# Split roots for head norms, and the delta rule's step sizes made beside the second block's projections

## The chip, the cores and the metric

One core of a Trainium2 chip runs the whole program. The metric is device time in microseconds of one execution; several runs are given by their median.

## What is computed

The reference sends 512 tokens of width 1024 through three blocks. The change touches the norms over heads in all three, and how the second block's mixer makes the inputs of its gated delta rule:

```
q = x * rsqrt(sum(x * x) + EPS)                # l2_norm, per head; k likewise
g = -exp(a_log) * softplus(a + dt_bias)        # a, b: 4 + 4 columns of the projection
beta = sigmoid(b)
gc = cumsum(g)                                 # in each chunk of 128 tokens
decay = exp(gc[i] - gc[j])                     # for i >= j
o = gated_delta_rule(q, k, v, g, beta)
o = o * rsqrt(mean(o * o) + EPS) * o_norm_w * silu(z)
```

Of the same form as the last line are the norm of the first block's four gated heads (with a sigmoid gate) and that of the third block's eight retention heads.

## The kernel before

Activations lie transposed: 128 features on the partitions, 512 tokens on the free axis, so a block of 128 features is a tile of 128x512. Matrix products of full weight are made as three fp32r products of rounded halves: VectorE rounds the weights (CAST) and takes the rest (`Parts.rest`, L75), ScalarE or VectorE does so for the activations. Each part of the program is a block of its own with one stream of instructions for each engine and semaphores between them; the engines meet at a block's end.

`project_and_gate` (L1586) is one such block. `projections` (L664) runs 24 units there, n = 0 to 23, each 24 products of 128x512 into one PSUM bank of four. TensorE waits for the split weights of unit n and for the bank (L708 to L716), and then calls `pe_beside(n)` for what is put between units. VectorE splits the weights of unit n + 1 into one of two buffers once unit n - 1 is done, and then calls `dve_out(n)`. ScalarE waits for the unit and calls `act_out(n)`. SyncE fetches weights into a ring of four as they are split. Units 0 to 7 feed the spatial gating (ScalarE Gelu, a norm, 16 transposes behind unit 6); units 8 to 19 are q, k and v, for which `ShortConv` (L1456) has ScalarE copy the bank (L1469), VectorE run four taps (L1476, L1480) and ScalarE apply Silu (L1471); units 20 to 23 are the gate z. Behind units 19 to 22 TensorE mixes tokens (L1639, 16 records each).

`delta_steps` (L1729) is the next block: TensorE makes the eight columns a and b from the fp32 tile `h` (L1758); VectorE runs the softplus series on 128x16 tiles, each step waiting for the one before (L1824 to L1839); TensorE turns g to rows (L1764), and VectorE makes the cumulative sums in a high and a low part (L1848 to L1863). ScalarE squares the eight heads of q and k (L1776). Then `delta_products` (L1870) makes key and query products.

`HeadRows` (L1328) does the norm over heads in four places, here and in `hgrn_and_conv` (L1243), `head_norm` of the delta rule and `head_norm` of the retention: TensorE sums each head's squares into one row (`sum`, L1359), ScalarE takes the root (L1364), VectorE inverts it (L1369), and TensorE spreads each row over 128 partitions by an fp32 product with a selector (`spread_to`, L1373). An fp32 product of 512 columns shows as two records. VectorE then multiplies by spread root, gain and gate: L1311 and L1314 in the first block, L1413 and L1417 in `head_norm`, L1843 in `delta_steps`.

## Time and profile before

| | |
|---|---|
| median of 3 runs | 4001.98 us (4001.32 to 4007.59) |
| the profiled execution | 4003.19 us |
| its span, first to last instruction | 4001.6 us |
| PE busy in the span | 3678.8 us (92%) |
| DVE busy | 2587.2 us (65%) |
| ACT busy | 1144.2 us (29%) |
| POOL busy | 338.2 us (8%) |

PE is TensorE, PEld its weight loads, DVE VectorE, ACT ScalarE, POOL GpSimd, SP SyncE. Shares are means over many stages, so the rows below are taken from single stretches, in us from the span's start. PEclk is the granted TensorE clock, where 1.00 is 2.4 GHz and 0.50 is 1.2 GHz. A timeline row has start, duration, engine, line, operation, output and inputs, and in brackets the idle time before it and what ended that.

### The profile page before, as it was taken

The numbers are of one execution on the slowest core, as the hardware profiler recorded it, in microseconds if no ns is written. First come the engines' busy times: TensorE is split into PE (matmuls) and PEld (weight loads), VectorE is DVE, ScalarE is ACT, GpSimd is POOL, SyncE is SP. The second block draws the span as 40 slices with busy tenths as digits, with TensorE's granted clock in tenths as the row PEclk, the third lists the DMA queues.
The fourth block names the chain that finished last, engine by engine and source line by source line (L and its number), as shares of the span: only waits on it lengthen the run. The fifth ranks groups of instructions, "written<-read, shape, count | busy, mean of one in ns | idle before, by whom it ended". The sixth has DMA issues, their size and how long they took to land. (4 is left out here: it accounts for less than half of the span.)

```text
span 4001.6 us, 49800 instructions
## 1 busy us (share of the span) xinstructions
PE 3678.8 (92%) x18769; PEld 3150.9 (79%) x18769; DVE 2587.2 (65%) x4184; ACT 1144.2 (29%) x1967; POOL 338.2 (8%) x281
## 2 busy tenths in 40 slices
PE   8999988799988997989999979999979989789998
PEld 7877655588766685789999979999957939667776
DVE  4546567644556665378999868888866547655544
ACT  1100223211013231133578853333332113502200
POOL 0000001000000020003212222222200000000000
PEclk9999999899989888999999999999989989899999
DMA  4324310233342001248889889999923211023232
GB/s 153 95 99 167 96 29 18 91 95 94 137 148 68 28 1 49 67 137 285 290 304 321 308 320 343 354 352 352 329 93 92 64 33 53 1 84 89 79 110 79
DMA packets 201101, 591.10 MB, mean 148 GB/s; under 512 B 23360, under 2 KB 81600, under 8 KB 198976
## 3 DMA queue, kind: packets, MB, share of 16 engines
q1 hardware_dynamic: 164048, 454.34, 34.6%
q0 software_dynamic: 36864, 134.23, 9.2%
q8 instruction: 119, 1.95, 0.2%
q14 instruction: 70, 0.57, 0.0%
HBM read 536.07 MB, written 52.43 MB: 147 GB/s over the span
## 5 line engine op out<-in xcount | busy, mean ns | idle before, releaser
L75 DVE TENSOR_TENSOR w_lo<-w_ring,w_hi 128x1024 fp32r<-128x1024 f32 (+1 forms) x336 | 424.6, 1264 | 11.6
L618 DVE CAST w_hi<-w_ring 128x1024 fp32r<-128x1024 f32 (+1 forms) x272 | 194.2, 714 | 353.4 <-PE banks L572 333.8
L572 PE MATMUL banks<-x_hi,w_hi 128*128 128x512 f32 x896 | 355.3, 397 | 29.0 <-DVE x_lo L75 29.0
L2547 PE MATMUL up_ps<-h_hi,u_hi 128*128 128x384 f32 x1024 | 351.0, 343 | 18.1 <-DVE u_lo L75 17.9
L2855 PE MATMUL out_ps<-w_hi,v_hi 128*128 128x384 f32 x1024 | 342.9, 335 | 18.3 <-DVE w_lo L75 18.3
L572 PE MATMUL banks<-x_lo,w_hi 128*128 128x512 f32 x896 | 354.0, 395 | 0.0
L572 PE MATMUL banks<-x_hi,w_lo 128*128 128x512 f32 x896 | 353.7, 395 | 0.0
L2547 PE MATMUL up_ps<-h_lo,u_hi 128*128 128x384 f32 x1024 | 344.3, 336 | 0.0
L2547 PE MATMUL up_ps<-h_hi,u_lo 128*128 128x384 f32 x1024 | 343.9, 336 | 0.0
L2855 PE MATMUL out_ps<-w_lo,v_hi 128*128 128x384 f32 x1024 | 342.6, 335 | 0.0
L2855 PE MATMUL out_ps<-w_hi,v_lo 128*128 128x384 f32 x1024 | 342.6, 335 | 0.0
L572 PE MATMUL banks<-hidden_hi,w_hi 128*128 128x512 f32 x608 | 240.3, 395 | 20.1 <-DVE w_lo L75 20.1
L572 PE MATMUL banks<-hidden_hi,w_lo 128*128 128x512 f32 x608 | 239.0, 393 | 0.0
L572 PE MATMUL banks<-hidden_lo,w_hi 128*128 128x512 f32 x608 | 239.0, 393 | 0.0
L2869 ACT ACTIVATE v_hi<-expert_tiles 128x1024 fp32r<-128x1024 f32 x128 | 135.9, 1062 | 333.0 <-PE out_ps L2855 326.2
L572 PEld LDWEIGHTS banks<-x_hi,w_hi 128*128 128x128 f32 x896 | 169.3, 189 | 73.7 <-issue 19.5
L75 DVE TENSOR_TENSOR v_lo<-expert_tiles,v_hi 128x1024 fp32r<-128x1024 f32 x128 | 156.8, 1225 | 97.0 <-ACT v_hi L2869 96.9
L2547 PEld LDWEIGHTS up_ps<-h_hi,u_hi 128*128 128x128 f32 x1024 | 194.0, 189 | 20.8 <-DVE u_lo L75 20.6
L2360 POOL DMA_INDIRECT gathered<-peer_u_rows,expert_ids x128 | 149.7, 1170 | 716.6 <-DVE gathered L2367 386.3
L2855 PEld LDWEIGHTS out_ps<-w_hi,v_hi 128*128 128x128 f32 x1024 | 192.7, 188 | 19.2 <-DVE v_lo L75 19.2
L572 PEld LDWEIGHTS banks<-x_hi,w_lo 128*128 128x128 f32 x896 | 169.4, 189 | 38.9
L572 PEld LDWEIGHTS banks<-x_lo,w_hi 128*128 128x128 f32 x896 | 169.5, 189 | 37.6
(597 smaller groups left out, 7896.4 us busy)
## 6 DMA issues: line engine op xcount, KB each, us to landing
expert_tiles<-peer_u SPq DMA_DIRECT2D x128, 512.0 KB
expert_tiles<-peer_v SPq DMA_DIRECT2D x128, 512.0 KB
w_ring<-w_in SPq DMA_DIRECT2D x104, 512.0 KB, 3.7
w_ring<-ffn_up SPq DMA_DIRECT2D x88, 512.0 KB, 3.6
w_ring<-w_ff SPq DMA_DIRECT2D x64, 512.0 KB, 3.8
ada_ring<-w_ada SPq DMA_DIRECT2D x48, 512.0 KB, 6.2
peer_acts<-act_ring SPq DMA_DIRECT2D x128, 192.0 KB
peer_gates<-staging SPq DMA_DIRECT2D x12, 2048.0 KB, 11.2
```

The lines of the kernel that those rows point to most:

```text
L75: return nc.vector.tensor_tensor(self.lo[at], value, self.hi[at].bitcast(F32), ALU.subtract)
L572: last = nc.tensor.matmul(banks[:, j, s, 0:n], a[:, u % 2, k, :], b[:, g * kg + k, x_from + c:x_from + c + n], start=(g == 0 and k == 0 an ...
L618: nc.vector.tensor_copy(w_parts.hi[:, u % 2], ring[:, u % slots]).then_inc(hi_ready, 1)
L2360: return self.p.nc.gpsimd.indirect_dma_start(self.ring[:, u, :], None, table, bass.IndirectOffsetOnAxis(ap=self.ids[:, j:j + 1], axis=0)) \
L2547: last = nc.tensor.matmul(up_ps[:, n % 3, 0:DENSE], a[:, n % 2, k, :], b[:, k, P:T], start=(k == 0 and part_ == 0), stop=(k == DB - 1 and ...
L2855: last = nc.tensor.matmul(out_ps[:, b, P:T], a[:, n % 2, b * P:b * P + P], r[:, n % 2, :], start=(n == 0 and part == 0), stop=(n == NKEYS ...
L2869: nc.scalar.activation(v.hi[:, n % 2, :], slot(n), ACT.Copy).then_inc(v_hi_ready, 1)
```

## The change

Head norms without a `room` now split the inverted root into two fp32r parts on VectorE and spread it by two fp32r products; gain and gate are multiplied ahead of the root. The block `delta_steps` is gone. A class `DeltaSteps` has its work in pieces, called with the unit's number n from `pe_beside`, `act_out` and `dve_out` of `project_and_gate`; the columns a and b come from 24 split products, and its norm keeps a `room`, so that its roots are not split. Its tiles lie in `h` and in the place of v. The projections have three PSUM banks in place of four, and `side` five.

```diff
-            norm_rows = HeadRows(p, c2, H, RMS_EPS, 1.0 / P, kd[0:H, 1, 0:H * P + T])
+            norm_rows = HeadRows(p, c2, H, RMS_EPS, 1.0 / P)
...
+                for h in range(H):
+                    sl = slice(h * T, h * T + T)
+                    dve.wait_ge(sq_ready, h + 1)
+                    nc.vector.scalar_tensor_tensor(out=gate[:, sl], in0=o_ps[:, h, :], scalar=norm_g[:, h:h + 1],
+                                                   in1=gate[:, sl], op0=ALU.mult, op1=ALU.mult).then_inc(gated, 1)
                 norm_rows.invert(dve)
+                dve.wait_ge(gated, H)
                 for h in range(H):
                     sl = slice(h * T, h * T + T)
                     dve.wait_ge(norm_rows.spread, h + 1)
-                    nc.vector.tensor_tensor(gate[:, sl], gate[:, sl], kv_ps[:, h % 3].rearrange("p a t -> p (a t)"), ALU.mult) \
-                        .then_inc(gated, 1)
-                    dve.wait_ge(gated, h + 1)
-                    nc.vector.scalar_tensor_tensor(out=mix[:, h, :], in0=o_ps[:, h, :], scalar=norm_g[:, h:h + 1],
-                                                   in1=gate[:, sl], op0=ALU.mult, op1=ALU.mult).then_inc(scaled, 1)
+                    nc.vector.tensor_tensor(mix[:, h, :], gate[:, sl], kv_ps[:, h % 3].rearrange("p a t -> p (a t)"), ALU.mult) \
+                        .then_inc(scaled, 1)
...
+    def __init__(self, p, ctx, nb, eps, scale, room=None, sums=None):
         self.p, self.nb, self.eps, self.scale = p, nb, eps, scale
         self.strip = p.sb(ctx, "strip", [P, 2 * nb - 1])
-        room = p.sb(ctx, "head_rows", [nb, nb * P + T])[:] if room is None else room
-        self.sel, self.root = room[:, 0:nb * P].rearrange("a (b m) -> a b m", b=nb), room[:, nb * P:nb * P + T]
+        self.split = room is None
+        if self.split:
+            self.sel = p.sb(ctx, "sel", [nb, nb, P], F32R)[:]
+            self.root = p.sb(ctx, "head_root", [nb, T])[:]
+            self.parts = Parts(p, ctx, "head_root", [nb, T])
+        else:
+            self.sel, self.root = room[:, 0:nb * P].rearrange("a (b m) -> a b m", b=nb), room[:, nb * P:nb * P + T]
...
     def invert(self, dve):
         dve.wait_ge(self.rooted, 1)
-        self.p.nc.vector.reciprocal(self.root, self.root).then_inc(self.inverted, 1)
+        nc = self.p.nc
+        nc.vector.reciprocal(self.root, self.root).then_inc(self.inverted, 1)
+        if self.split:
+            dve.wait_ge(self.inverted, 1)
+            nc.vector.tensor_copy(self.parts.hi[:], self.root).then_inc(self.rounded, 1)
+            dve.wait_ge(self.rounded, 1)
+            self.parts.rest(nc, (slice(None),), self.root).then_inc(self.apart, 1)
 
     def spread_to(self, pe, b, bank):
-        pe.wait_ge(self.inverted, 1)
-        self.p.nc.tensor.matmul(bank, self.sel[:, b, :], self.root, start=True, stop=True).then_inc(self.spread, 1)
+        nc = self.p.nc
+        if self.split:
+            pe.wait_ge(self.apart, 1)
+            nc.tensor.matmul(bank, self.sel[:, b, :], self.parts.hi[:], start=True, stop=False)
+            nc.tensor.matmul(bank, self.sel[:, b, :], self.parts.lo[:], start=False, stop=True).then_inc(self.spread, 1)
+        else:
+            pe.wait_ge(self.inverted, 1)
+            nc.tensor.matmul(bank, self.sel[:, b, :], self.root, start=True, stop=True).then_inc(self.spread, 1)
...
             norm_.prepare(dve)
+            for b in range(nb):
+                dve.wait_ge(sq_ready, b + 1)
+                nc.vector.scalar_tensor_tensor(out=o[:, b, :], in0=o[:, b, :], scalar=gain[:, b:b + 1], in1=gate[:, b, :],
+                                               op0=ALU.mult, op1=ALU.mult).then_inc(gated, 1)
             norm_.invert(dve)
-            for b in range(nb + 1):
-                if b < nb:
-                    dve.wait_ge(norm_.spread, b + 1)
-                    nc.vector.scalar_tensor_tensor(out=o[:, b, :], in0=o[:, b, :], scalar=gain[:, b:b + 1], in1=banks[:, b % 4, :],
-                                                   op0=ALU.mult, op1=ALU.mult).then_inc(scaled, 1)
-                if b:
-                    dve.wait_ge(scaled, b)
-                    nc.vector.tensor_tensor(dst[:, b - 1, :], o[:, b - 1, :], gate[:, b - 1, :], ALU.mult).then_inc(gated, 1)
             dve.wait_ge(gated, nb)
+            for b in range(nb):
+                dve.wait_ge(norm_.spread, b + 1)
+                nc.vector.tensor_tensor(dst[:, b, :], o[:, b, :], banks[:, b % 4, :], ALU.mult).then_inc(scaled, 1)
+            dve.wait_ge(scaled, nb)
...
-        nc.scalar.activation(self.dst[:, n, :], self.acc[:, j, :], ACT.Silu).then_inc(bank_free, 1)
+        nc.scalar.activation(self.dst[:, n, :], self.acc[:, j, :], ACT.Silu).then_inc(self.placed, 1)
+        act.wait_ge(self.placed, n + 1)
+        act.sem_inc(bank_free, 1)
...
+        steps = DeltaSteps(p, ctx, h, qkv, small, w_ab)
...
-        side = p.ps(ctx, "side", [P, 4, T])
+        side = p.ps(ctx, "side", [P, 5, T])
+        steps.place(ctx, uv[:, 4:8, :], (side[:, 2, :], side[:, 3, :], side[:, 4, :]))
...
+            steps.tensor(pe, n)
             if n in range(Z[0] - 1, Z[3]):
                 b = n - Z[0] + 1
                 pe.wait_ge(rows_taken, 4)
-                if b >= 2:
-                    pe.wait_ge(biased, 2 * (b - 1))
                 for j in range(2):
+                    if b:
+                        pe.wait_ge(biased, 2 * (b - 1) + j + 1)
                     for c in range(NC):
-                        last = nc.tensor.matmul(side[:, 2 * (b % 2) + j, c * P:c * P + P], v_rows[:, c, b, :], wT[:, 2 * b + j, :],
+                        last = nc.tensor.matmul(side[:, j, c * P:c * P + P], v_rows[:, c, b, :], wT[:, 2 * b + j, :],
...
+            if n == V[0]:
+                act.wait_ge(landed, 16 * len(tables))
+            steps.scalar(act, n)
...
+            if n == QKV[0]:
+                dve.wait_ge(rows_taken, 4)
+            steps.vector(dve, n)
...
-        projections(p, h_parts, d["w_in2"], [(0, T)] * 24, 4, act_out, dve_out, normed_tokens, {}, pe_beside=pe_beside)
...
+        projections(p, h_parts, d["w_in2"], [(0, T)] * 24, 3, act_out, dve_out, normed_tokens, {}, pe_beside=pe_beside)
...
+        self.squares = (self.square_room, room[:, 3, :])
+        self.norm = HeadRows(p, ctx, 2 * H, RMS_EPS, 1.0, room[0:2 * H, 0:3, :].rearrange("p a t -> p (a t)"), banks[2][0:2 * H, :])
...
+    def spread_heads(self, n):
+        return {18: (0, 1, 2), 19: (3, 4, 5), 20: (6, 7)}.get(n, ())
+
+    def tensor(self, pe, n):
+        nc, H, bank = self.p.nc, HEADS2, self.bank
+        if n == 1:
+            pe.wait_ge(self.w_ready, 2)
+            for k in range(DB):
+                for part, (a, b) in enumerate(self.parts.products(self.h_parts)):
+                    last = nc.tensor.matmul(bank[0:2 * H, :], a[:, k, :], b[:, k, :],
+                                            start=(k == 0 and part == 0), stop=(k == DB - 1 and part == 2))
+            last.then_inc(self.projected, 1)
+        if n == 3:
+            pe.wait_ge(self.raw_taken, 1)
+            for c in range(NC):
+                last = nc.tensor.transpose(bank[:, c * 2 * H:(c + 1) * 2 * H], self.raw[:, c * P:c * P + P],
+                                           self.p.ident[0:2 * H, 0:2 * H])
+            last.then_inc(self.logits_ready, 1)
+        if n == 6:
+            pe.wait_ge(self.g_ready, 1)
+            pe.wait_ge(self.beta_ready, 1)
+            for c in range(NC):
+                last = nc.tensor.transpose(bank[0:H, c * P:c * P + P], self.g[:, c, :], self.p.ident)
+            last.then_inc(self.rows_turned, 1)
+        b = n - self.FIRST_HEAD - 1
+        if 0 <= b < 2 * H:
+            if b == 0:
+                pe.wait_ge(self.row_taken, 1)
+            pe.wait_ge(self.sq_ready, b + 1)
+            self.norm.sum(pe, b, self.squares[b % 2])
+        for b in self.spread_heads(n):
+            if b >= 3:
+                pe.wait_ge(self.scaled, b - 2)
+            self.norm.spread_to(pe, b, self.banks[b % 3])
+
+    def scalar(self, act, n):
+        nc, H, bank = self.p.nc, HEADS2, self.bank
+        if n == 0:
+            nc.scalar.activation(self.parts.hi[:], self.w_ab[:], ACT.Copy).then_inc(self.w_ready, 1)
+            nc.scalar.activation(self.small[:, 0, :], self.small[:, 0, :], ACT.Exp).then_inc(self.a_ready, 1)
+        if n == 2:
+            act.wait_ge(self.projected, 1)
+            nc.scalar.activation(self.raw, bank[0:2 * H, :], ACT.Copy).then_inc(self.raw_taken, 1)
+        if n == 4:
+            act.wait_ge(self.neg_ready, 1)
+            nc.scalar.activation(self.u, self.u, ACT.Exp).then_inc(self.exp_ready, 1)
+            nc.scalar.activation(self.beta[:], self.logits()[:, :, H:], ACT.Sigmoid).then_inc(self.beta_ready, 1)
+        if n == 7:
+            act.wait_ge(self.rows_turned, 1)
+            nc.scalar.activation(self.g_row, bank[0:H, :], ACT.Copy).then_inc(self.row_taken, 1)
+        b = n - self.FIRST_HEAD
+        if 0 <= b < 2 * H:
+            if b >= 2:
+                act.wait_ge(self.norm.summed, b - 1)
+            nc.scalar.activation(self.squares[b % 2], self.qkv[:, b, :], ACT.Square).then_inc(self.sq_ready, 1)
+        if n == 15:
+            act.wait_ge(self.sides_set, 9)
+            act.wait_ge(self.sums_ready, 2)
+            nc.scalar.activation(self.left[32:32 + H, :], self.right[0:H, :], ACT.Copy).then_inc(self.copied, 1)
+            nc.scalar.activation(self.left[96:96 + H, :], self.lo, ACT.Copy).then_inc(self.copied, 1)
+            nc.scalar.activation(self.right[64:64 + H, :], self.lo, ACT.Copy).then_inc(self.copied, 1)
+        if n == 17:
+            self.norm.take_root(act)
+        if n == 20:
+            act.wait_ge(self.ends_ready, 2)
+            nc.scalar.activation(self.grown, self.grown, ACT.Exp).then_inc(self.end_exp, 1)
+            nc.scalar.activation(self.decayed, self.decayed, ACT.Exp).then_inc(self.end_exp, 1)
+        if n == 23:
+            act.wait_ge(self.copied, 3)
+            act.wait_ge(self.end_exp, 2)
...
+        if n == 1:
+            dve.wait_ge(self.w_ready, 1)
+            self.parts.rest(nc, (slice(None),), self.w_ab[:]).then_inc(self.w_ready, 1)
+            nc.vector.memset(keep, 1.0).then_inc(self.sides_set, 1)
+            nc.vector.memset(left, 0.0).then_inc(self.sides_set, 1)
...
+        if n == 4:
+            dve.wait_ge(self.logits_ready, 1)
+            then(nc.vector.tensor_tensor(pre, self.logits()[:, :, 0:H], over(self.small[:, 1, :].unsqueeze(1), [P, NC, H]), ALU.add))
+            nc.vector.scalar_tensor_tensor(out=u, in0=pre, scalar=-1.0, in1=pre, op0=ALU.mult, op1=ALU.min).then_inc(self.neg_ready, 1)
+        if n == 6:
+            dve.wait_ge(self.exp_ready, 1)
+            then(nc.vector.tensor_scalar(z, u, 2.0, None, ALU.add))
+            then(nc.vector.reciprocal(s, z))
...
+            dve.wait_ge(self.a_ready, 1)
+            nc.vector.scalar_tensor_tensor(out=self.g, in0=self.dt, scalar=-1.0, in1=over(self.small[:, 0, :].unsqueeze(1), [P, NC, H]),
+                                           op0=ALU.mult, op1=ALU.mult).then_inc(self.g_ready, 1)
+        if n == 8:
+            self.norm.prepare(dve)
+            dve.wait_ge(self.row_taken, 1)
+            dve.wait_ge(self.sides_set, 9)
+            then(nc.vector.tensor_tensor_scan(hi, keep, g_row, 0.0, ALU.mult, ALU.add))
+            dve.sem_inc(self.sums_ready, 1)
+        if n == 9:
+            then(nc.vector.memset(prev[:, 0:1], 0.0))
+            then(nc.vector.tensor_tensor(prev[:, 1:], hi[:, 0:T - 1], keep[:, 1:], ALU.mult))
+            then(nc.vector.tensor_tensor(lo, hi, prev, ALU.subtract))
+        if n == 10:
+            then(nc.vector.tensor_tensor(err, hi, lo, ALU.subtract))
...
+        if n == 14:
+            then(nc.vector.tensor_tensor_scan(lo, keep, err, 0.0, ALU.mult, ALU.add))
+            dve.sem_inc(self.sums_ready, 1)
+        if n == 15:
+            nc.vector.tensor_tensor(self.grown, hi, lo, ALU.add).then_inc(self.ends_ready, 1)
...
+        if n == 18:
+            nc.vector.tensor_tensor(self.decayed, err, g_row, ALU.add).then_inc(self.ends_ready, 1)
+            self.norm.invert(dve)
+        for b in self.spread_heads(n - 1):
+            dve.wait_ge(self.norm.spread, b + 1)
+            nc.vector.scalar_tensor_tensor(out=self.qkv[:, b, :], in0=self.qkv[:, b, :], scalar=float(P) ** -0.5 if b < H else 1.0,
+                                           in1=self.banks[b % 3], op0=ALU.mult, op1=ALU.mult).then_inc(self.scaled, 1)
+        if n == 23:
+            dve.wait_ge(self.scaled, 2 * H)
+            dve.wait_ge(self.step, self.n)
...
-                delta_steps(p, h, w_ab, small, qkv, beta, left, right, head_mask, grown, decayed)
...
-def delta_steps(p, h, w_ab, small, qkv, beta, left, right, head_mask, grown, decayed):
```

Units 11 to 13, 16 and 17 have one VectorE step each of the old sequence; units 2 and 3 have memsets. `DeltaSteps.__init__` and `place` only name tiles and semaphores. At the end `delta_rule` calls `delta_products` at once.

## Rows read from the trace of the kernel before

**Rows 1.** Windows: stretch, us, busy by engine (PE to POOL), PEclk, DMA share, GB/s

```profile
1264.00:1326.00 62.00, 62.00 (x264) 48.80 (x263) 47.52 (x62) 16.29 (x26) 0.00 (x0) 1.00 0.29 85
...
1362.50:1404.70 42.20, 33.79 (x100) 17.33 (x100) 25.29 (x53) 14.21 (x22) 0.00 (x0) 0.66 0.00 1
```

**Rows 2.** Waits between 1362.5 and 1404.7: us in total, times, longest us

```profile
PEld spread L1373 <- DVE head_rows L1369: 8.1, 1, 8.1
```

**Rows 3.** Timeline, units 18 and 19 of the second block's projections

```profile
1326.26 0.40 PE L716 MATMUL banks<-h_hi,w_hi 128*128 128x512 f32 x1
...
1327.09 0.49 DVE L1476 TENSOR_SCALAR acc<-raw,conv_w 128x512 f32<-128x512 f32 x1 [1.00 <-ACT raw L1469]
...
1329.97 0.63 ACT L1471 ACTIVATE qkv<-acc 128x512 f32<-128x512 f32 x1 [2.91 <-DVE acc L1480]
...
1330.57 1.23 DVE L75 TENSOR_TENSOR w_lo<-w_ring,w_hi 128x1024 fp32r<-128x1024 f32 x1
...
1331.87 1.95 PE L1639 MATMUL side<-wT,v_rows 128*128 128x128 f32 x16
```

**Rows 4.** Waits between 1264 and 1326, units 8 to 18

```profile
PEld banks L716 <- DVE w_lo L75: 1.9, 9, 0.3
```

**Rows 5.** Timeline, the first product behind the stage of steps

```profile
1404.74 2.04 PE L1903 MATMUL kk_ps<-qkv 128*128 128x128 f32 x8 [1.25 <-PEq L1737]
```

**Rows 6.** Windows around three places where PE's clock fell or rose

```profile
681.80:686.00 4.20, 0.00 (x0) 0.02 (x1) 3.34 (x1) 0.68 (x1) 0.00 (x0) 1.00 0.00 0
...
686.00:687.00 1.00, 0.99 (x2) 0.46 (x3) 0.00 (x0) 0.00 (x0) 0.00 (x0) 0.93 0.00 0
...
687.00:692.00 5.00, 5.00 (x7) 1.67 (x5) 4.17 (x6) 0.00 (x0) 0.00 (x0) 0.50 0.00 0
...
1376.50:1382.00 5.50, 5.50 (x17) 1.07 (x14) 2.17 (x7) 1.87 (x2) 0.00 (x0) 1.00 0.00 0
...
1404.70:1410.00 5.30, 5.26 (x25) 5.29 (x26) 0.16 (x1) 1.34 (x2) 0.00 (x0) 0.50 0.00 0
...
1542.50:1547.00 4.50, 4.45 (x11) 3.56 (x12) 4.12 (x7) 0.00 (x0) 0.00 (x0) 0.50 0.47 154
```

**Rows 7.** Timeline, PE in the stage of steps

```profile
1379.07 0.60 PE L1764 MATMUL row_ps<-consts,g 128*4 128x128 f32 x4
...
1379.60 2.74 PE L1359 MATMUL sums<-sq,strip 128*8 128x512 f32 x6
```

**Rows 8.** Timeline, DVE in the stage of steps

```profile
1373.94 0.17 DVE L1828 TENSOR_SCALAR z<-u 128x16 f32<-128x16 f32 x1 [0.38 <-ACT small L1779]
...
1377.16 0.17 DVE L1839 SCALAR_TENSOR_TENSOR g<-dt,small 128x16 f32<-128x16 f32 x1
...
1382.51 0.68 DVE L1852 TENSOR_TENSOR lo<-right,grown 4x512 f32<-4x512 f32 x1
```

**Rows 9.** Timeline, ACT behind unit 4

```profile
1243.71 1.28 ACT L1654 ACT_TABLE_LOAD   x1 [2.89 <-PE side L1623]
...
1245.01 0.69 ACT L1654 ACTIVATE v_rstd<-side,v_eps 128x512 f32<-128x512 f32 x1
```

**Rows 10.** Timeline, DVE in the three head norms

```profile
682.52 3.34 DVE L1369 RECIPROCAL kd<-kd 4x512 f32<-4x512 f32 x1 [8.62 <-ACT kd L1364]
...
693.10 0.75 DVE L1314 SCALAR_TENSOR_TENSOR mix<-o_ps,cols,proj 128x512 f32<-128x512 f32 x1
...
1519.38 0.41 DVE L1350 COPY head_rows<-consts 4x512 f32<-4x512 f32 x1
...
1525.59 3.34 DVE L1369 RECIPROCAL head_rows<-head_rows 4x512 f32<-4x512 f32 x1 [5.80 <-ACT head_rows L1364]
...
1535.96 1.28 DVE L1417 TENSOR_TENSOR mix<-o,mix 128x512 f32<-128x512 f32 x2
...
3273.41 3.34 DVE L1369 RECIPROCAL head_rows<-head_rows 8x512 f32<-8x512 f32 x1 [10.61 <-ACT head_rows L1364]
...
3290.80 1.28 DVE L1417 TENSOR_TENSOR mix<-qT,mix 128x512 f32<-128x512 f32 x2
```

More of the change, by code:

```diff
@@ L1328 @@
 class HeadRows:
-    def __init__(self, p, ctx, nb, eps, scale, room=None):
+    def __init__(self, p, ctx, nb, eps, scale, room=None, sums=None):
         self.p, self.nb, self.eps, self.scale = p, nb, eps, scale
         self.strip = p.sb(ctx, "strip", [P, 2 * nb - 1])
-        room = p.sb(ctx, "head_rows", [nb, nb * P + T])[:] if room is None else room
-        self.sel, self.root = room[:, 0:nb * P].rearrange("a (b m) -> a b m", b=nb), room[:, nb * P:nb * P + T]
+        self.split = room is None
[5 more added lines that the diff above has]
+            self.sel, self.root = room[:, 0:nb * P].rearrange("a (b m) -> a b m", b=nb), room[:, nb * P:nb * P + T]
         self.eps_col = p.sb(ctx, "eps_col", [nb, 2])
-        self.sums = p.ps(ctx, "sums", [nb, T])
-        self.prepared, self.summed, self.rooted, self.inverted, self.spread = p.sems(
-            ctx, "prepared", "summed", "rooted", "inverted", "spread")
+        self.sums = p.ps(ctx, "sums", [nb, T])[:] if sums is None else sums
+        self.prepared, self.summed, self.rooted, self.inverted, self.rounded, self.apart, self.spread = p.sems(
+            ctx, "prepared", "summed", "rooted", "inverted", "rounded", "apart", "spread")
     def prepare(self, dve):
@@ L1363, in take_root @@
         act.wait_ge(self.summed, self.nb)
-        self.p.nc.scalar.activation(self.root, self.sums[:], ACT.Sqrt, bias=self.eps_col[:, 0:1], scale=self.scale) \
+        self.p.nc.scalar.activation(self.root, self.sums, ACT.Sqrt, bias=self.eps_col[:, 0:1], scale=self.scale) \
             .then_inc(self.rooted, 1)
@@ L1579, in mixer2, with project_and_gate @@
         landed, = p.sems(ctx, "tables_landed")
[L1580 removed]
+        steps = DeltaSteps(p, ctx, h, qkv, small, w_ab)
+        project_and_gate(p, x, h, mix, qkv, z, ln3, gain, shift, gm_norm, sum3, causal, conv_w, landed, steps,
                          ((causal[:], d["causal"]), (masks[:], d["level_masks"]), (w_ab[:], d["w_ab"]), (conv_w[:], d["conv_w2"]),
                           (small[:].rearrange("p a h -> p (a h)"), d["delta_small"].rearrange("a h -> (a h)").partition_broadcast(P))))
[L1583 to L1586 removed]
+        delta_rule(p, steps, masks, causal, qkv, z, mix[:, 4:8, :], o_norm)
+def project_and_gate(p, x, h, mix, qkv, z, ln3, gain, shift, gm_norm, sum3, causal, conv_w, landed, steps, mixer_tables):
     nc, d = p.nc, p.dram
@@ L1595, in project_and_gate @@
         h_parts = Parts(p, ctx, "h", [P, DB, T])
+        steps.prepare(h_parts)
         uv = p.sb(ctx, "uv", [P, 8, T])
@@ L1685, in dve_out @@
                     out = mix[rows, b, :].rearrange("p (c t) -> p c t", t=P)
-                    nc.vector.tensor_tensor(out, side[rows, 2 * (b % 2) + j, :].rearrange("p (c t) -> p c t", t=P),
+                    nc.vector.tensor_tensor(out, side[rows, j, :].rearrange("p (c t) -> p c t", t=P),
                                             over(bs[rows, b:b + 1, :], [64, NC, P]), ALU.add).then_inc(biased, 1)
@@ L1703, in delta_rule @@
+def delta_rule(p, steps, masks, causal, qkv, z, dst, o_norm):
     H = HEADS2
     with ExitStack() as ctx:
-        beta = p.sb(ctx, "beta", [P, NC, H])
+        beta, left, right, head_mask = steps.beta, steps.left, steps.right, steps.head_mask
+        grown, decayed = steps.grown, steps.decayed
         col = p.sb(ctx, "col", [P, 2, NC, H])
```

211 lines of the change are left out of this document (71 added, 140 removed).

## The prediction

> **What bounds the kernel now.** Times are us. I first read busy time by stage, the stretches that the change touches [rows 1]. In the second block's run of projections (units 8 to 18 lie in 1264 to 1326) PE is busy for all 62.00, at the full clock, 2.4 GHz: 264 products, 0.235 each, so a unit of 24 is 5.64. DVE is busy there for 47.52 and ACT for 16.29. In the stage behind it, the delta rule's steps, PE works 33.8 of 42.2 at a mean granted clock of 0.66, and neither DVE (25.3) nor ACT (14.2) fills it: a chain. The waits of that stage [rows 2] show its largest link: 8.1 for the reciprocal of the roots. So 42.2 of mostly serial work could lie beside a run in which DVE and ACT have room; but PE has none there, and whatever PE takes along is paid in full.
>
> How much room DVE has, the timeline tells [rows 3]: unit 18 ends at 1326.26, DVE idles 1.00 for ACT's copy, convolves from 1327.09, and the split of the next weights ends at 1331.80, 5.54 behind the unit's end. DVE keeps pace with a unit of 5.64 by a hair: in this stretch PE waited nine times for those weights, 1.9 together [rows 4]. Any work for DVE beyond the 1.00 costs, unless PE's unit grows too.
>
> **What goes.** The stage of steps runs from 1362.5 to the first product of the next stage at 1404.74 [rows 1, 5]: 42.2 go, with one boundary between blocks. The next stage now starts behind products at full speed. Before, its first 5.30 ran at 1.2 GHz, PE busy 5.26 with 25 records [rows 6]; ACT waits for these, so half of it, 2.6, goes too. Bounds 0 and 2.6; I take 2.6, since unit 23 runs at the full clock up to one boundary earlier.
>
> **What the run of projections gains, on PE.**
> - Behind unit 1: the step sizes' logits, 24 products of 512 columns, 5.64 (before, 64 small ones).
> - Behind units 3 and 6: four transposes each, at 0.60 as in the old row [rows 7], 1.2. Behind unit 6 PE also waits for the softplus chain: on DVE from 1373.94 to 1377.33, 3.4 [rows 8], begun behind the split of unit 7's weights, while PE has unit 6 and 16 transposes. I estimate 0.5 left over; bounds 0 and 3.4.
> - Behind units 9 to 16: a sum of squares each. Six records took 2.74 [rows 7], two make a head: 8 x 0.91 = 7.3.
> - Behind unit 18: PE waits for the inverted roots. ACT ends unit 17's Silu 4.34 behind the unit (1329.97 + 0.63 against 1326.26) [rows 3]; then the table of Sqrt, 1.28, and the root, 0.69 [rows 9]: 6.3 or so, 0.7 after unit 18 has ended at 5.64. The reciprocal takes 3.34 [rows 10], with hand-overs: stall 4.3. Queued behind the wait on PE are the spreads and unit 19; behind the root on ACT the copy of unit 18, 0.6 late; behind the reciprocal on DVE that unit's conv and the split for unit 20, for which PE, itself late, does not wait.
> - Three heads are then spread by the old fp32 products (this norm has a room, so its roots are not split). After an idle stretch of 4.20 the first two records took 0.99 and the clock then stood at 0.50 [rows 6]: 1.0 for the first head, 2 x 1.7 for the others, 4.4.
> - Unit 19 then begins at 1.2 GHz. In the nearest start of a run PE stood at 0.50 for 4.5 [rows 6], which loses half: 2.2. Bounds 0 and 4.5.
> - Behind units 19 and 20, three and two heads more, without a wait before them: 5 x 0.91 = 4.5.
>
> Sum: 5.6 + 1.2 + 0.5 + 7.3 + 4.3 + 4.4 + 2.2 + 4.5 = 30.0.
>
> **What I cost at nothing, and what hides it.** DVE's single steps, one in most units from 9 to 17, at 0.68 each [rows 8], sit ahead of the conv, in the 1.00 of idle; where a sum of squares makes PE's unit 6.55, there is 0.91 more, which also hides unit 9's two (1.4) and unit 14's scan. If that cover fails, 7.5 is due. The memsets and the 0.4 of unit 4 lie in units that have no conv. Squares, copies and two Exp go to ACT, busy a quarter of the run. ACT's new wait for the tables behind unit 0 and DVE's for the turned rows behind unit 8 have only work behind them that is due a unit later. Three projection banks for four: a bank is due again two units later, and ACT frees it within one, though the conv's release now waits for its Silu to land. The token mixer's products wait for each bias singly, which DVE does within the next unit. No DMA is added or moved past another; SP's fetches follow the weight splits as before, and POOL has no part.
>
> **The three head norms** (first block, four heads; delta rule, four; retention, eight). The gate and gain products leave the end and go ahead of the root, where DVE idles anyway. Added on the path behind the reciprocal: rounding 4x512, 0.41 by the nearest copy, and the rest, 0.68 [rows 8, 10], with hand-overs 1.15. The spread falls from two fp32 records a head to two fp32r products. None of four or eight rows is in the trace: at 1.2 GHz a 512-column product is 0.41 (11 in 4.45) [rows 6], at 2.4 GHz 0.235, and not faster than fp32 would be 0.86. I take half clock, as the old spreads had it: 0.86 a head, then one DVE product of 0.69 behind the last. Hand-overs, 0.15 and 0.24, are those of the old spreads. From the reciprocal's end to the last product it was 8.0, 8.3 and 15.3 [rows 10]; it becomes 1.15 + 0.15 + 0.86 + 0.24 + 3 x 0.86 + 0.69 = 5.7 for four heads and 9.1 for eight. Gain 2.3 + 2.6 + 6.2 = 11.1; at the full clock DVE's 0.72 a head would set it, 14.
>
> **Sum.** 42.2 + 2.6 + 11.1 - 30.0 = 25.9 less. The profiled execution took 4003.2 (span 4001.6 and 1.6 around it), so 3977; it stands 1.2 over the median 4002.0, which becomes **3976**. Its own range: +9 if the stall and the clock cost their worst, -8 if head norms and unit 19 get the full clock: 3968 to 3985.
>
> **Rivals.**
> 1. The clock does not fall in the gap behind unit 18: spreads 2.7 for 4.4, unit 19 loses nothing, and the short norms get it too: 3.9 + 2.8 less, **3969**. Against it: after 4.20 idle it did fall [rows 6].
> 2. DVE paces the run: its 7.5 are not hidden, **3983**. For it: the 1.9 of waits [rows 4]. Against it: the 0.91 that each sum gives.
> 3. The other side: the clock stays at 1.2 GHz from the gap to the run's end, because short spreads follow behind units 19 and 20. Place: units 19 to 23, five times 5.64 more (2.2 of it counted), five heads 4.0 more, the mixer's 16 records behind four units, 1.95 each [rows 3], 7.8 more: +38, **4014**. It decides once half speed lasts for 52 beyond what I count (26 / 0.5), some four of these five units. Against it: dense runs came back to 1.00 after 4.5, and sums of eight columns ran at 1.00 [rows 6]. If it ends after two units, the time is within 0.2%.
> 4. The split doesn't do what it says: fp32r with few rows as slow as fp32. Then the norms gain nothing and pay the 1.15 less the shorter tail, **3989**.
> 5. A switch of ACT's table takes longer than its load. In this trace a load of 1.28 at 1243.71 is followed by its activation at 1245.01, so 1.30 in all [rows 9]; the sum stands on that. The Trainium skill, ScalarE: Activation LUTs, section What ACT_TABLE_LOAD costs, puts every switch at about 2.66, with a drain beside the load. By that rule the root behind unit 17 would be 1.4 later, and the time **3977.4**; the trace does not show the drain.
>
> **How the numbers follow.** Forecast 0.61, rival 1 0.16, rival 2 0.09, rival 3 0.04 and 0.03 for its short form, rival 4 0.04, rival 5 0.03. What a measurement here tells from no change is about 0.2%, 8. Faster: all but rival 3, 0.93; the same 0.03; slower 0.04. The range takes in the forecast's own, rivals 1, 2 and 5 with the bounds of the unknown prices on either side: 3964 to 3988.
>
> **What would show it.** Right: no stage of steps between the last unit and the first product of keys; units 9 to 16 at 6.5; one stall of PE of 4.3 behind unit 18 with the clock at 0.50 after it; spreads of the short norms at 0.86 a head. Wrong: waits of PE for split weights in units 10 to 17 (rival 2), a clock of 0.50 in units 21 to 23 (rival 3), spreads at 1.7 (rival 4), or a wait longer than 1 behind any other unit.

## The result, and the profile after

The changed kernel took 3994.19 us (median of 7 runs, 3985.18 to 3998.93), the kernel before 4002.32 beside it: a ratio of 0.9973 [0.9961, 0.9984]; the ratio is one of means, with its 95% interval, and the medians are 8.1 apart. It is faster, by 0.27% and not by the 0.65% forecast, and the time lies above the range. The profiled execution of after spans 3992.0, against 4001.6 before; outside its span lie 2.2, against 1.6.

The windows of after over the run of projections (us of the stretch, busy time and count by engine from PE to POOL, PEclk, DMA share, GB/s):

```profile
1264.00:1326.00 62.00, 62.00 (x251) 44.28 (x250) 46.36 (x65) 20.49 (x33) 0.00 (x0) 1.00 0.26 77
...
1338.00:1350.00 12.00, 7.74 (x13) 3.40 (x12) 10.71 (x12) 3.87 (x5) 0.00 (x0) 0.70 0.15 44
1350.00:1360.00 10.00, 10.00 (x35) 6.70 (x35) 2.91 (x5) 0.74 (x2) 0.00 (x0) 0.84 0.01 2
1360.00:1372.00 12.00, 12.00 (x55) 9.32 (x54) 9.76 (x14) 4.23 (x6) 0.00 (x0) 0.86 0.00 0
1372.00:1380.00 8.00, 8.00 (x45) 6.87 (x44) 4.47 (x7) 1.17 (x2) 0.00 (x0) 1.00 0.01 2
```

The first line answers to the first of [rows 1]: PE is as full as before, and DVE, which has the step sizes' work now, is no busier than before (46.36 for 47.52), though the units are longer and fewer of them fall into the stretch. The stage of steps is gone: the first product of keys, 1404.74 in [rows 5], comes right behind the run, and its row, read from the timeline, is

```profile
1393.11 1.13 PE L1987 MATMUL kk_ps<-qkv 128*128 128x128 f32 x8 [0.94 <-PEq L670]
```

It takes 1.13 where it took 2.04: this stage does begin at the full clock. A part of what was paid for it stands in the second to fourth window, whose clock is 0.70, 0.84 and 0.86. The timeline of after, from unit 18's last rows on, shows why:

```profile
1336.78 0.63 ACT L1491 ACTIVATE qkv<-acc 128x512 f32<-128x512 f32 x1 [2.99 <-DVE acc L1502]
...
1337.51 1.28 ACT L1372 ACT_TABLE_LOAD   x1
...
1338.26 0.40 PE L716 MATMUL banks<-h_hi,w_lo 128*128 128x512 f32 x1
...
1338.81 0.68 ACT L1372 ACTIVATE uv<-side,eps_col 8x512 f32<-8x512 f32 x1
...
1339.52 3.34 DVE L1378 RECIPROCAL uv<-uv 8x512 f32<-8x512 f32 x1 [0.32 <-ACT uv L1372]
...
1342.92 5.48 PE L1393 MATMUL side<-uv 8*128 8x512 f32 x6 [4.26 <-DVE uv L1378]
...
1348.33 0.80 PE L716 MATMUL banks<-h_hi,w_hi 128*128 128x512 f32 x1
...
1356.24 2.84 PE L1393 MATMUL side<-uv 8*128 8x512 f32 x6
...
1359.01 2.97 PE L1665 MATMUL side<-wT,v_rows 128*128 128x128 f32 x16
```

Silu, table, root and reciprocal follow each other, and PE stands for 4.26 behind unit 18. Then six records (three heads) take 5.48 at 1.2 GHz; the same six behind unit 19 take 2.84 at 2.4 GHz. A sum of squares in a unit looks like this in the same view:

```profile
1286.12 0.40 PE L716 MATMUL banks<-h_hi,w_lo 128*128 128x512 f32 x1
1286.45 1.02 PE L1367 MATMUL side<-uv,strip 128*8 128x512 f32 x2
1287.40 0.50 PE L716 MATMUL banks<-h_hi,w_hi 128*128 128x512 f32 x1
1287.74 0.40 PE L716 MATMUL banks<-h_lo,w_hi 128*128 128x512 f32 x1
```

Two projections in a row are 0.23 apart; here the sum starts 0.33 behind the one ahead of it, and the projection behind it 0.95 after it and 0.34 before the next. So a sum costs 1.17, not 0.91: its two records and the passage in and out.

The head norms, in DVE's timeline of after (delta rule, then retention), answer to [rows 10]:

```profile
1514.91 3.34 DVE L1378 RECIPROCAL head_root<-head_root 4x512 f32<-4x512 f32 x1 [4.52 <-ACT head_root L1372]
1518.29 0.41 DVE L1381 CAST head_root_hi<-head_root 4x512 fp32r<-4x512 f32 x1
1518.74 0.68 DVE L75 TENSOR_TENSOR head_root_lo<-head_root,head_root_hi 4x512 fp32r<-4x512 f32 x1
...
1523.29 0.69 DVE L1437 TENSOR_TENSOR mix<-o,spread 128x512 f32<-128x512 f32 x1 [0.17 <-PE spread L1390]
...
3267.24 3.34 DVE L1378 RECIPROCAL head_root<-head_root 8x512 f32<-8x512 f32 x1 [4.05 <-ACT head_root L1372]
...
3279.03 0.69 DVE L1437 TENSOR_TENSOR mix<-qT,spread 128x512 f32<-128x512 f32 x1 [0.17 <-PE spread L1390]
```

From the end of the reciprocal to the last product it is 5.7 and 9.1, as forecast. But in the delta rule's norm the sums ahead of the root took longer, as PE's timelines show, the first row of after and the one row of before (eight records each), and two heads' spreads behind:

```profile
1507.68 6.49 PE L1367 MATMUL sums<-sq,strip 128*4 128x512 f32 x8 [3.15 <-ACT sq L1413]
1519.47 0.79 PE L1389 MATMUL spread<-head_root_hi,sel 4*128 4x512 f32 x1 [5.31 <-DVE head_root_lo L75]
1520.07 0.62 PE L1390 MATMUL spread<-head_root_lo,sel 4*128 4x512 f32 x1
1520.49 0.62 PE L1389 MATMUL spread<-head_root_hi,sel 4*128 4x512 f32 x1
1520.92 0.62 PE L1390 MATMUL spread<-head_root_lo,sel 4*128 4x512 f32 x1
```

```profile
1521.24 3.60 PE L1359 MATMUL sums<-sq,strip 128*4 128x512 f32 x8 [3.14 <-ACT sq L1393]
```

**Where the time went, stage by stage.** Each figure is the distance from the first start of one instruction to the first start of another in a profile's timeline, read to a tenth, so that a figure can be off by 0.1; the run of projections goes to the start of the last of its `h_hi`, `w_hi` products. "Again" columns are second profiles of the same two kernels; the other kernels are those of the experiments.

| stage | before | before again | after | after again | norms only | steps only | late | steps late |
|---|---|---|---|---|---|---|---|---|
| run of projections | 152.5 | 152.4 | 185.7 | 185.7 | 152.4 | 185.7 | 175.1 | 175.2 |
| then to the first key product | 43.9 | 44.0 | 1.8 | 1.8 | 43.9 | 1.8 | 1.8 | 1.8 |
| key products, to the inverse | 19.2 | 19.1 | 17.3 | 17.3 | 19.2 | 17.3 | 17.3 | 17.2 |
| first block's head norm | 28.8 | 28.8 | 26.6 | 26.6 | 26.6 | 28.9 | 26.6 | 28.8 |
| delta rule's norm, to the routing scores | 178.8 | 178.8 | 179.3 | 179.2 | 175.9 | 182.7 | 176.9 | 180.2 |
| retention's head norm | 39.1 | 40.5 | 34.1 | 34.0 | 34.2 | 39.0 | 34.1 | 39.0 |
| experts up | 656.2 | 658.0 | 659.1 | 656.9 | 656.9 | 656.3 | 658.9 | 655.6 |
| experts down | 566.5 | 565.4 | 570.5 | 566.5 | 565.7 | 570.1 | 566.5 | 567.1 |
| state space stage | 193.7 | 196.5 | 196.3 | 196.4 | 196.5 | 197.3 | 196.2 | 193.7 |
| all others | 2122.9 | 2119.6 | 2121.3 | 2119.7 | 2121.6 | 2122.2 | 2121.0 | 2123.3 |
| span | 4001.6 | 4003.1 | 3992.0 | 3984.1 | 3992.9 | 4001.3 | 3974.4 | 3981.9 |

The first six lines are what the change touches: 462.3 before, 444.8 after, 17.5 less. The other lines, whose code is the same, took 7.9 more in the first profile of after and 0.2 more in its second.

### The profile page after: what moved, and what is told of

Its sections match the earlier page's. It is cut to its first block and busy times, and to the rows that moved or that the text cites. A ratio compares the mean times of both kernels' runs of the same rounds, so it can differ in the third digit from the quotient of the medians.

```text
span 3992.0 us, 49755 instructions
## 1 busy us (share of the span) xinstructions
PE 3670.5 (92%) x18733; PEld 3149.6 (79%) x18733; DVE 2590.0 (65%) x4191; ACT 1149.9 (29%) x1974; POOL 335.7 (8%) x281
## 5 line engine op out<-in xcount | busy, mean ns | idle before, releaser
L75 DVE TENSOR_TENSOR w_lo<-w_ring,w_hi 128x1024 fp32r<-128x1024 f32 (+1 forms) x336 | 424.5, 1263 | 11.6
L572 PE MATMUL banks<-x_hi,w_hi 128*128 128x512 f32 x896 | 355.5, 397 | 28.9 <-DVE x_lo L75 28.8
L2631 PE MATMUL up_ps<-h_hi,u_hi 128*128 128x384 f32 x1024 | 351.8, 344 | 19.1 <-DVE u_lo L75 19.1
```

Of the source, the lines that this page charges most:

```text
L75: return nc.vector.tensor_tensor(self.lo[at], value, self.hi[at].bitcast(F32), ALU.subtract)
L572: last = nc.tensor.matmul(banks[:, j, s, 0:n], a[:, u % 2, k, :], b[:, g * kg + k, x_from + c:x_from + c + n], start=(g == 0 and k == 0 an ...
L2631: last = nc.tensor.matmul(up_ps[:, n % 3, 0:DENSE], a[:, n % 2, k, :], b[:, k, P:T], start=(k == 0 and part_ == 0), stop=(k == DB - 1 and ...
```

## Experiments

My theory was that each move did what it says, that the stall behind unit 18 with the low clock behind it was the dearest new cost, and that the rest of the miss was the clock falling in other pauses, by other amounts, in stages with the same code. Against it stood: the new arrangement of banks and memory slows work elsewhere, the split roots don't gain, or the stall is paid in some other place whatever one does.

**The two kernels again.** The changed kernel without an edit, twice, and the kernel before without an edit.

> The changed kernel once more, nothing edited. Theory A: the stages that the change does not touch took 9.8 us longer in the profiled execution after than in that before (3567.8 against 3558.0) by chance, because TensorE's clock fell at other stalls there; then their sum differs from 3567.8 by 3 us or more in this execution or the next ones, while the touched stages stay within 3 us (hgrn norm 26.3, mixer 357.7, retention norm 24.2). Theory B: the change itself slows the untouched stages (tiles at other places, other DMA moments); then their sum is within 2 us of 3567.8 here and in every kernel that has the change.

> The changed kernel once more, unedited, beside the kernel before on the same chip. Theory A (the clock falls in other stalls, and by other amounts, from one execution to the next, the median being some 14 to 17 below the kernel before): median 3985 to 3991, and its single times spread over 4 or more. Theory B (the first comparison's 3994 is what the kernel takes, and the second one's 3986 was chance): median 3992 to 3996.

> The kernel before, nothing edited, for a second profile of its stages. The third block's state-space part behind its projections took 193.7 us in the first profile, and 196.2 to 197.3 in all five others so far. Theory A (the granted clock falls or not at stalls, by the moment): that stage reads between 193.7 and 197, with 41 us at 1.2 GHz where it reads 193.7 and some 48 where it reads 196.3; the two stages of the experts differ from 656.2 and 566.5 by up to 4. Theory B (the change slows these stages): 193.7, 656.2 and 566.5 again, within 1.

The changed kernel took 3986.47 (3986.23 to 3990.58, 5 runs) against 4003.7, a ratio of 0.9960 [0.9947, 0.9974], and 3989.38 (3982.29 to 3992.07, 5 runs) against 4001.74, 0.9959 [0.9945, 0.9973]. Over the 17 runs of the three comparisons its median is 3989.4, from 3982.3 to 3998.9. The kernel before, looked at again, spans 4003.1. In the three comparisons the medians gain 8.1, 17.2 and 12.4, so 3994 is on the high side of what the kernel takes; the windows of the experts' second stage show one such difference, first in after, then in after again (same columns as above):

```profile
2370.00:2940.50 570.50, 547.70 (x3096) 541.02 (x3097) 448.66 (x539) 200.88 (x277) 129.53 (x125) 0.98 0.92 328
```

```profile
2366.70:2933.20 566.50, 546.26 (x3096) 539.58 (x3096) 448.80 (x539) 201.02 (x277) 131.30 (x125) 0.98 0.93 331
```

The counts of PE, DVE, ACT and POOL are the same, or within one; 4.0 differ. Of the granted clock's record, 27.8 of the first stretch are at 1.2 GHz and 20.4 of the second; half of the difference is 3.7, most of the 4.0. The state space stage, where before stands out with 193.7, took 196.5 in before again: it isn't slowed by the change, the first profile of before was short there.

**The parts alone.** Split roots alone (the stage of steps stays, its norm unsplit), and the move of the steps alone (the head norms as before).

```diff
 norms only:
-        steps = DeltaSteps(p, ctx, h, qkv, small, w_ab)
...
+        delta_rule(p, h, w_ab, small, masks, causal, qkv, z, mix[:, 4:8, :], o_norm)
 steps only, in HeadRows.spread_to:
-            nc.tensor.matmul(bank, self.sel[:, b, :], self.parts.hi[:], start=True, stop=False)
-            nc.tensor.matmul(bank, self.sel[:, b, :], self.parts.lo[:], start=False, stop=True).then_inc(self.spread, 1)
+        self.p.nc.tensor.matmul(bank, self.sel[:, b, :], self.root, start=True, stop=True).then_inc(self.spread, 1)
```

> Only the head norms are changed (split roots, gain and gate ahead of the root); the block of the delta rule's steps stays, its roots unsplit. Forecast's terms: 2.3 us less in the first block's norm, 2.6 in the delta rule's, 6.2 in the retention's, 11 in all, about 3991. Theory A: the delta rule's norm gains its 2.6 us only where the sums of squares run at the full clock; the time is 3989 to 3995. Theory B, if the norms' tiles are the cause: the untouched stages are 8 to 10 us longer again, and the time is within 3 us of before.

> Only the delta rule's steps are moved beside the projections; the head norms are as before. From the profile after: 9.0 us less from the start of the projections to the first product of keys, 2.0 more in the stage behind it, 11 in all, about 3991. Theory A: 3989 to 3995, and the run of projections is 33 us longer than before, as after. Theory B, if the moved steps are the cause: untouched stages 8 to 10 us longer, time within 3 us of before.

Norms alone: 3994.5 (3989.72 to 3998.58, 11 runs) against 4003.7, 0.9976 [0.9967, 0.9985]. Steps alone: 4000.94 (3990.49 to 4005.63, 11 runs), 0.9989 [0.9980, 0.9998]. The norms give most of what they were counted at, 9.2 of 11.1. The steps give 2.8, where 42.2 + 2.6 - 30.0 = 14.8 was forecast. That also fails the 11 that was expected of it, and its time is within 3 of before, as the rival there had it. In the table they lose it in two places: the run of projections costs 33.2, and the delta rule's norm, which steps alone leaves in its old form, takes 182.7 against 178.8. In norms alone the same stretch takes 175.9, 2.9 less, as forecast. Its sums are the row to look at in PE's timeline of norms only:

```profile
1519.19 3.60 PE L1367 MATMUL sums<-sq,strip 128*4 128x512 f32 x8 [3.14 <-ACT sq L1413]
```

The same eight records behind the same pause of 3.1 take 3.60 here and 6.49 in after. In steps only, which has no split, they take 6.49 too. So the 2.6 was earned by the split and eaten by the clock.

The rival, that the moved steps slow the stages with the same code, is answered by the sums of the table's last four lines: 3547.2, 3539.5, 3545.9, 3542.6 and 3539.7 with the moved steps (after, after again, steps only, late, steps late), 3539.3, 3539.5 and 3540.7 without them. They are not 8 to 10 longer each time; with the moved steps they vary more. A slowing of a few us in the mean is not excluded, since the medians gain 8.1, 17.2 and 12.4 where the touched stages are 17.5 shorter.

**The spreads a unit later.** The roots of the first three heads are spread behind unit 19 in place of 18, the others behind 20 and 21; once on the changed kernel, once on steps alone.

```diff
-        return {18: (0, 1, 2), 19: (3, 4, 5), 20: (6, 7)}.get(n, ())
+        return {19: (0, 1, 2), 20: (3, 4, 5), 21: (6, 7)}.get(n, ())
```

> The changed kernel with the spreads of the key and query norms each one unit later: behind units 19, 20 and 21 instead of 18, 19 and 20. If the stall behind unit 18 is the wait for the inverted roots, it is gone: 4.3 us of waiting, 1.8 of spreads at 1.2 GHz and 2 to 3 of units 19 and 20 at 1.2 GHz, so the run of projections takes 178 us instead of 186 and the time is 7 to 8 us below the changed kernel. Rival: the short spreads pull the clock down by themselves, so that only the wait of 4.3 us goes and the clock still falls between units 19 and 22.

> Only the move of the step sizes, without the split roots, and with the spreads of roots behind units 19 to 21. Steps alone took 185.7 in the run of projections and 182.7 in the delta rule's norm stretch. Theory A (the stall behind unit 18 and the clock that falls there cost 10.6, and nothing of this hangs on the split roots): the run takes 175 to 176, the norm stretch 178 to 183, the median is 10 to 13 below that of steps alone, so 3988 to 3991. Theory B (the stall is paid again elsewhere when the split roots are not there): the median stays within 5 of the 4001 of steps alone.

On the changed kernel: 3976.92 (3974.03 to 3979.39, 5 runs) against 4003.7, 0.9934 [0.9920, 0.9947]. On steps alone: 3984.93 (3982.57 to 3989.84, 5 runs) against 4001.74, 0.9956 [0.9943, 0.9970], more than expected: besides the run, its state space stage is 3.6 shorter than in steps only and the delta rule's norm 2.5. In both kernels the run of projections takes 10.5 less, where some 8 was expected of the first. Late is faster than both kernels of the case. The windows of late over it:

```profile
1332.00:1338.00 6.00, 6.00 (x27) 4.68 (x25) 4.70 (x8) 2.28 (x3) 0.00 (x0) 1.00 0.31 89
1338.00:1350.00 12.00, 11.99 (x54) 8.63 (x54) 11.43 (x14) 4.29 (x7) 0.00 (x0) 1.00 0.16 45
1350.00:1360.00 10.00, 10.00 (x47) 7.03 (x46) 9.77 (x15) 4.56 (x6) 0.00 (x0) 1.00 0.00 0
1360.00:1372.00 12.00, 12.00 (x57) 9.02 (x56) 8.42 (x12) 0.60 (x1) 0.00 (x0) 1.00 0.00 1
```

No stall is left and the clock is 1.00 throughout, though all eight spreads are there: it was the pause that brought the clock down, not the short products. The second fall of after, behind unit 19, has no pause of PE just ahead of it (10.00 busy of 10.00 in the window from 1350); it is absent in late too, but how the first fall leads to it is not shown. In late the root ends as in after, and the reciprocal (1338.97 to 1342.31) ends 1.5 before the spreads (1343.80) start.

**Fewer banks alone.** The kernel before with three projection banks for four and a five-bank side buffer.

```diff
-        side = p.ps(ctx, "side", [P, 4, T])
+        side = p.ps(ctx, "side", [P, 5, T])
...
-        projections(p, h_parts, d["w_in2"], [(0, T)] * 24, 4, act_out, dve_out, normed_tokens, {}, pe_beside=pe_beside)
+        projections(p, h_parts, d["w_in2"], [(0, T)] * 24, 3, act_out, dve_out, normed_tokens, {}, pe_beside=pe_beside)
```

> The kernel before with three banks for the second block's projections and five side banks, as after, and nothing else of the change. A unit of 24 products took 5.62 us before and 5.49 after. If the place of the banks sets this, a unit takes 5.49 here and the run of projections 149 us instead of 152.5; if the weights' or activations' places in SBUF or the moved work do, it takes 5.62 and 152.5. The other cost of fewer banks, a wait for a bank, is expected to be nothing.

One run, 4004.57, with 152.4 in the run of projections and units 5.62 apart, as before. Three banks cost nothing, and they are not why a plain unit of after takes 5.49. What is, stays open: norms only has 5.62, steps only 5.49, so it comes with the moved steps.

**Moving the moment of the pause.** If the delta rule's norm loses time because of the moment at which its pause comes, shifting all that is ahead of it should change it. One, three and six memsets of 0.91 were put on VectorE ahead of the inverse:

```diff
+            for r in range(6):
+                nc.vector.memset(X[:, 0:8, :], 0.0).then_inc(held, 1)
+                dve.wait_ge(held, r + 1)
             for j in range(H):
                 nc.vector.tensor_tensor(N_l[:, 0, head(j), :], N[:, head(j), :], over(masks[:, 1:2, :], [P, NC, P]), ALU.mult) \
```

> The changed kernel with one idle write more on VectorE, a memset of 128x1024 with a wait for it, ahead of the delta rule's inversion, so that all that follows comes about 1 us later. Theory A: in the delta rule's norm the sums of squares ran at 1.2 GHz in the two profiles of the changed kernel, only because the clock fell in the pause ahead of them at that moment; about 1 us later they run at 2.4 GHz as before the change, and the stretch from that norm to the scores takes 175.5 to 177 us instead of 179.2, so that the delay costs less than it adds: the sum from the inversion to the scores is 2 to 3 us shorter. Rival: the sums are slow because of what the change does in that norm (the products of gain and gate on VectorE beside them); then the stretch stays at 179.2 and 1 us is lost.

> The changed kernel with three memsets of 0.91 each on VectorE ahead of the delta rule's inverse, so that all behind it starts some 1.8 to 2.7 later (a single one was absorbed). The code of the stretch from the squares of the delta rule's norm to the routing scores is as it was. Theory A (how long the clock stays low there hangs on the moment at which the pause ahead of the sums comes): the low-clock time of the stretch, 40.7 in the changed kernel, moves by over 1.5, and the stretch, 179.2, by over 0.8. Theory B (the low-clock time hangs on the work in the stretch alone): 179.2 within 0.4, low-clock time within 0.8.

> The same with six memsets, so that all behind the inverse starts some 4.5 to 5.5 later. Theory A: the stretch moves by over 0.8 from the 179.2 of the changed kernel in this run or in the one with three memsets, and anywhere between 175.9 and 182.7. Theory B: 179.2 within 0.4 in both.

One memset: 3985.61 (3979.65 to 3988.24, 4 runs), 0.9953 [0.9938, 0.9968], and the stretch took 179.1, so my theory's expectation failed. Three (one run): 3987.27, the stretch 179.2, so the expectation for it failed as well. But neither moved the pause: from the first key product to the chain behind the inverse both took 91.6 to 91.7, as after does, the inverse being that much shorter (70.8 for 74.4 with three). With six (one run, 3987.82) that distance became 94.4, 2.8 more, and the stretch went to 177.2. Its sums in PE's timeline of that kernel, and in that of late, whose pause comes 11 earlier than in after:

```profile
1511.23 5.13 PE L1367 MATMUL sums<-sq,strip 128*4 128x512 f32 x8 [3.15 <-ACT sq L1413]
```

```profile
1496.62 4.91 PE L1367 MATMUL sums<-sq,strip 128*4 128x512 f32 x8 [3.14 <-ACT sq L1413]
```

The clock's record has 40.7 at 1.2 GHz in this stretch in after, 34.1 with six memsets and in late; the stretch is 2.0 and 2.3 shorter. The same instructions behind the same pause lose more or less by when it comes, in these two cases: not shifted, no difference; shifted, a difference. Why a given moment is better was not found.

**Two more edits on top of late.** The log decays are turned behind unit 7 instead of 6, and in the head norms the squares go ahead of the dummy root that loads the table.

```diff
-        if n == 6:
+        if n == 7:
...
+                nc.scalar.activation(sq[:, b, :], o[:, b, :], ACT.Square).then_inc(sq_ready, 1)
+            norm_.warm(act)
```

> The changed kernel with three edits: the spreads one unit later (as in the run named late), the turn of g to rows behind unit 7 instead of unit 6, and in the two head norms of the delta rule and the retention the squares ahead of the load of the Sqrt table. Theory: PE's wait of 0.4 and the low clock behind unit 6 go, 2 us of the run of projections (173 for 175); the squares start 1.4 us earlier in each of the two norms, with a shorter pause of PE ahead of the sums, so 1.4 us and in the first of them up to 3 more. Time 3970 to 3973 where late had 3977 beside a kernel before of 4004, a ratio of 0.992. Rival: the table load is then in front of the root and takes the same 1.4 us there: the norms gain nothing, ratio 0.993.

3975.67 (3969.35 to 3978.2, 5 runs) against 4003.85, 0.9927 [0.9914, 0.9941]: not to be told from late, and above the 3970 to 3973 expected. The squares show in its profile all the same. The pause ahead of the delta rule's sums is shorter, the table loads beside them (1496.33, for 1.28), and the sums run at the full clock:

```profile
1494.87 3.59 PE L1367 MATMUL sums<-sq,strip 128*4 128x512 f32 x8 [1.84 <-ACT sq L1412]
```

From the first product into `vn_ps`, over 20 ahead of them, to the routing scores it takes 197.8 for late's 199.2. That is only 1.4 less, and the clock is at 1.2 GHz for 34.1 in both: it falls behind the sums instead, and for longer. The run of projections stayed at 175.2, so the wait behind unit 6 was no cost; unit 6 is long for another reason. It begins at 1.2 GHz, in best as in after, behind waits of PE in units 4 and 5 that are there before the change too. The windows over units 5 and 6, of after and then, at about the same place in the run, of before:

```profile
1250.00:1254.00 4.00, 2.19 (x10) 1.51 (x9) 3.96 (x4) 3.44 (x5) 0.00 (x0) 1.00 0.00 0
1254.00:1258.00 4.00, 4.00 (x11) 3.13 (x11) 3.97 (x6) 0.00 (x0) 0.00 (x0) 0.57 0.42 131
```

```profile
1246.00:1250.00 4.00, 3.24 (x14) 2.26 (x12) 3.96 (x3) 1.59 (x2) 0.00 (x0) 1.00 0.00 0
1250.00:1254.00 4.00, 3.06 (x13) 2.51 (x14) 4.00 (x6) 0.00 (x0) 0.00 (x0) 1.00 0.36 131
```

Unit 5 lasts 7.88 and is short of work in both kernels; the clock follows with a fall only in after.

## Why the prediction was wrong

The sign held, and the stage of steps went as forecast. What failed are two prices that hang on PE's clock, in the run of projections and ahead of the delta rule's root; in the stages that it spoke of, the sum was too large by 8.4. Its range also took all other stages to stand still. Against the profiled execution, 25.9 less were forecast and 9.0 measured. The 16.9 between them: 3.2 in the run of projections, 0.8 in the boundary and the key products, 3.1 in the delta rule's norm, 1.3 in the other two norms, 7.9 in stages with the same code, 0.6 outside the span.

- **"What the run of projections gains", 30.0: a step that failed, measured 33.2.** Unit by unit against before, in after's second profile: the logits 5.4 (forecast 5.6); units 3 and 6 2.2 (1.7), where the wait for the softplus chain was nothing and a low clock was 1.7; the units with sums 7.9 (7.3), by luck so near: a sum cost 1.17 and not 0.91, 2.1 more for eight, and the products beside it came down to 5.49 a unit, which gave 1.5 back; stall and three spreads 9.6 (8.7), the stall 4.3 as forecast and the spreads 5.4 for 4.4, since the clock had fallen by the first head already, unlike in [rows 6]; unit 19 with its spreads 6.0 (4.9) and unit 20 with its two 2.8 (1.8), because the clock fell a second time behind unit 19 (0.86 in the window from 1360). The other units gave back 0.7. The stall was in its place and of its size. What was mis-sized is the low clock behind it: the spreads and units 19 and 20 were counted at 11.1 (4.4, 4.9, 1.8) and took 14.2, because the clock was down for the first head and fell once more. The stall could also have been avoided, which the prediction didn't ask.
- **"The three head norms", 11.1: the other step that failed, measured 6.7.** The first block's gave 2.2 (2.3) and retention's 5.0 (6.2), with the spreads at 0.86 a head; retention's 6.2 came between the reciprocal's end and the last product (15.3 to 9.1), and 1.2 was lost behind it, ahead of the next stage's first copy on ACT (10.4 to 11.6). The delta rule's 2.6 came out as a loss of 0.5, because I took the clock ahead of the root to be that of before, in a stretch that the moved steps had shifted in time: the sum had no term for the sums of squares, which took 6.49 for 3.60. Norms alone show 2.9 gained there, steps alone 3.9 lost.
- **The range.** Its ends came from the change's own unknowns. It had nothing for other stages, where executions of one kernel differ by 8 and more: the changed kernel's 17 runs go from 3982 to 3999. With that the 3989 of all its runs lies just above the range, and 3994 well above it. That late took 3977 beside a forecast of 3976 confirms nothing: it has no stall, and the forecast counts one.
- **The rest.** 42.1 of 42.2 went with the stage of steps, and of the 2.6 for the next stage's full clock 1.9 came. What I cost at nothing was nothing: three banks, and DVE's single steps. A 512-column product at 1.2 GHz starts 0.43 behind the one ahead, not 0.41, which I read from a window that cuts the last one off; 0.86 a head is two of 0.43.

**The rivals.** Rival 1 (the clock doesn't fall behind unit 18): refuted, the window from 1338 has 0.70. In late, which has no stall, it doesn't fall. Rival 2 (DVE paces the run): refuted, unit 17, which has steps and no sum, lasts 5.61, and none of the nine waits of [rows 4] is left between 1264 and 1326. Rival 3 (the clock stays low to the run's end): refuted in its long form; the clock came back within unit 19, fell once more and stood at 1.00 from 1372. Rival 4 (fp32r with few rows as slow as fp32): refuted, 0.43 a product at 1.2 GHz, two to a head. Rival 5: the table behind unit 17 loads at 1337.51 for 1.28 and the root starts at 1338.81, 1.30 later. The Trainium skill, ScalarE: Activation LUTs, section What ACT_TABLE_LOAD costs, would have 2.66 with a drain; here ACT has no drain between them, and the measurement decides.

## What to carry to other kernels

Before a serial chain is hidden beside a dense run, look up the first moment at which its result exists, and let TensorE ask for it one unit later: here one line was worth 10.5, as the stall cost 4.3 and the low clock behind it more than that. A sum made from stretches at a known clock needs a term for the falls of the clock that a shift in time moves about, also in stages that the change doesn't touch: two profiles of the same kernel, laid side by side by stage, say how large that is. And the parts of a change are best tried apart: the split roots were 9 of what the whole gave, the move 3.

## What the runs showed of the hardware

- A unit of 24 products of 512 columns with nothing put beside it (unit 2) took 5.62 in every kernel with the old steps and 5.49 in every one with the moved steps, both at a granted clock of 1.00 (0.234 and 0.229 a product). Neither the number of banks nor the split roots is the cause; it wasn't found.
- A pause that is the same in two kernels was followed by a fall of the clock in one and not in the other: unit 5's waits, and the 3.1 ahead of the delta rule's sums, whose eight records took 3.60, 4.91, 5.13 or 6.49. Behind a pause of 1.84 they took 3.59.
- An fp32r product of 4 or 8 rows by 512 columns starts 0.43 behind the one ahead of it at 1.2 GHz, as the 512-column projections there do (0.43).
- Work added to VectorE ahead of the inverse, 0.91 or 2.7, left the distance from the first key product to the end of the inverse as it was; 5.5 made it 2.8 longer.
